# FFN output projections by seven block products, with the sums on GpSimd

### Which function is being tuned?

```python
def swiglu(x, w_in, w_out):
    a, b = jnp.split(x @ w_in, 2, axis=-1)
    return (jax.nn.silu(a) * b) @ w_out

for l in range(DEPTH):                                   # DEPTH = 2
    sh1, sc1, g1, sh2, sc2, g2, sh3, sc3, g3 = ada_mod(c, p['w_ada'][l], p['b_ada'][l])
    x = x + 0.5 * (1.0 + g1) * swiglu(modulate(x, p['ln_g'][l, 0], sh1, sc1), w_ffn1_in, w_ffn1_out)
    n = modulate(x, p['ln_g'][l, 1], sh2, sc2)
    mix, ckv, kpe, s = token_mixer(n, pos, p, l, ...)    # linear attention and latent attention
    x = x + (1.0 + g2) * mix
    x = x + 0.5 * (1.0 + g3) * swiglu(modulate(x, p['ln_g'][l, 2], sh3, sc3), w_ffn2_in, w_ffn2_out)
y = rmsnorm(x, p['final_g'])
```

### What was edited?

The ports become 6, 6, 6 and 4. In the first three, a pair of output tiles (an "out item", four to a port) is computed by seven block products of three 128-channel chunks each, in place of eight; the fourth port stays plain. That needs sums T_1 to T_4 of blocks of h, made per two pairs, mostly on GpSimd (add and low half) with the rounding on ScalarE, and sums of output weights on VectorE (`s_in_pair`, `s_late`). The low halves of three of an out item's four weight slots (a, b and c, 128x768 each) are made on GpSimd, except where the next item is a pair (all on VectorE) and for slot c of a port's first out item. The sums of weights have a second buffer, `s_u`. Loads of the next weights wait for the low halves in slots a and d as well. The results are put together and added to x in `out_item`. The core of the diff:

```diff
-PORT = (8, 8, 6)
-PBASE = (0, 8, 16)
-FFN_U = 2 * NFF + 3 * DC
+PORT = (6, 6, 6, 4)
+PBASE = (0, 6, 12, 18)
+NPORT, LASTP = len(PORT), len(PORT) - 1
+NOUT = DC // 2
+IBASE = (0, 10, 20, 30)
...
+OUT_WY = ((4, 5), (2, 3))
+HBLK = (B11, B21, B22, T_2, T_1, T_3, T_4)
...
+            def lo_a(n, half):
+                pool.wait_ge(hia_done, n + 1)
+                pool.tensor_tensor(w_lo[0][:, 0:2 * half, :],
+                                   raw[0][:, 0:2 * half * P].rearrange("p (c m) -> p c m", m=P),
+                                   w_hi[0][:, 0:2 * half, :].bitcast(F32), ALU.subtract).then_inc(a_ready, 1)
+            def lo_b(n, half):
+                pool.wait_ge(hib_done, n + 1)
+                pool.tensor_tensor(w_lo[1][:, 0:2 * half, :], s_t[:, 0:2 * half, :],
+                                   w_hi[1][:, 0:2 * half, :].bitcast(F32), ALU.subtract).then_inc(b_ready, 1)
+            def lo_c(n, half):
+                pool.wait_ge(hic_done, n + 1)
+                pool.tensor_tensor(w_lo[3][:, 0:2 * half, :], s_u[:, 0:2 * half, :],
+                                   w_hi[3][:, 0:2 * half, :].bitcast(F32), ALU.subtract).then_inc(c_ready, 1)
+            def h_sum(i, jj, out, a, b):
+                if jj:
+                    sum_low(pool, i, jj - 1)
+                pool.tensor_tensor(out[:], a[:], b[:], ALU.subtract).then_inc(hts2_done if i == T_2 else hts_done, 1)
+            def h_sum_low(i, jj, j):
+                sum_split(pool, i, jj)
+                pool.tensor_tensor(hb_lo[i][j][:], t_sum[i][:], hb_hi[i][j][:].bitcast(F32), ALU.subtract)\
+                    .then_inc(htl2_ready if i == T_2 else htl_ready, 1)
+            def even_sum(l, f, p, c):
+                n, jj = item(l, f, p, c), couple(l, f, p, c)
+                pool.wait_ge(hf1_done, n + 1)
+                if jj:
+                    sum_made(pool, T_2, jj - 1)
+                h_sum(T_1, jj, t_sum[T_1], g1[0], g0[0])
+            def odd_sums(l, f, p, c):
+                n, jj = item(l, f, p, c), couple(l, f, p, c)
+                pool.wait_ge(hf1_done, n + 1)
+                h_sum(T_3, jj, t_sum[T_3], g1[1], g1[0])
+                if c < PORT[p] - 1:
+                    sum_made(pool, T_1, jj)
+                    h_sum(T_2, jj, t_sum[T_2], g1[1], t_sum[T_1])
+                sum_made(pool, T_2, jj)
+                h_sum(T_4, jj, t_sum[T_4], g0[1], t_sum[T_2])
+            def odd_lows(l, f, p, c):
+                jj, j = couple(l, f, p, c), c // 2
+                if c < PORT[p] - 1:
+                    h_sum_low(T_2, jj, j)
+                h_sum_low(T_3, jj, j)
+                h_sum_low(T_4, jj, j)
+            def ffn(l, f):
+                for p in range(LASTP):
+                    for c in range(items(p)):
+                        if c >= first_pair(p) and c + 1 >= PORT[p] and c + 1 < items(p):
+                            n, half = seven(l, f, p, c) + 1, chunks(p, c + 1)
+                            lo_a(n, half)
+                            if c == PORT[p] - 1:
+                                h_sum_low(T_1, couple(l, f, p, c), c // 2)
+                            lo_b(n, half)
+                            if c >= PORT[p]:
+                                lo_c(n, half)
+                        elif c % 2 and c < PORT[p] and c >= first_pair(p):
+                            h_sum_low(T_1, couple(l, f, p, c), c // 2)
+                        if c < PORT[p]:
+                            if c % 2 == 0:
+                                even_sum(l, f, p, c)
+                            else:
+                                odd_sums(l, f, p, c)
+                                if c < first_pair(p):
+                                    h_sum_low(T_1, couple(l, f, p, c), c // 2)
+                                odd_lows(l, f, p, c)
...
+            def h_sums(l, f, p, c, which):
+                jj = couple(l, f, p, c)
+                for i in which:
+                    sum_made(act, i, jj)
+                    act.copy(hb_hi[i][c // 2][:], t_sum[i][:]).then_inc(hth_done, 1)
...
+                def out_first(p, c):
+                    n, k, jj = item(l, f, p, c), seven(l, f, p, c), couple(l, f, p, c - 1)
+                    w, y = banks_wy(p, c)
+                    half, z = chunks(p, c), BZ[n % 2]
+                    early, late = range(half - 1), range(half - 1, half)
+                    pe.wait_ge(b_ready, k + 1)
+                    pe.wait_ge(c12_done, k - 1)
+                    sum_low(pe, T_1, jj)
+                    product(1, 0, h_rows(p, T_1), w, True).then_inc(p5_mm, 1)
+                    ada_part(p, c)
+                    pe.wait_ge(chain_out, 3 * k + 1)
+                    if jj:
+                        sum_low(pe, T_2, jj - 1)
+                    product(1, half, h_rows(p, T_2), z, False, early)
+                    pe.wait_ge(c11_done, k - 1)
+                    product(0, half, h_rows(p, B21), y, True, early)
+                    sum_low(pe, T_2, jj)
+                    product(1, half, h_rows(p, T_2), z, False, late).then_inc(p6_mm, 1)
+                    pe.wait_ge(h0_ready, n)
+                    product(0, half, h_rows(p, B21), y, True, late).then_inc(p2_mm, 1)
...
+                for p in range(NPORT):
+                    for c in range(first_pair(p), items(p)):
+                        n, k = item(l, f, p, c), seven(l, f, p, c)
+                        new = p == 0 and c == PL
+                        first_out = c == PORT[p]
+                        z, half = BZ[n % 2], chunks(p, c)
+                        w, y = banks_wy(p, c)
+                        follows = after(p, c)
+                        if first_out:
+                            out_first(p, c)
+                        else:
+                            if new:
+                                tokens(T_2)
+                            pe.wait_ge(b_ready, k + 1)
+                            pe.wait_ge(chain_out, 3 * k + 1)
+                            product(1, half, operand(p, c, T_2), z, False).then_inc(p6_mm, 1)
+                            if new:
+                                tokens(T_1)
+                                pe.wait_ge(hf1_done, n0 + 1)
                             else:
+                                pe.wait_ge(c12_done, k - (c >= PORT[p]))
+                            product(1, 0, operand(p, c, T_1), w, True).then_inc(p5_mm, 1)
+                            ada_part(p, c)
                         if new:
                             tokens(T_3)
+                        if first_out:
+                            sum_low(pe, T_3, couple(l, f, p, c - 1))
                         pe.wait_ge(c_ready, k + 1)
                         pe.wait_ge(chain_out, 3 * k + 2)
+                        product(3, 0, operand(p, c, T_3), z, False).then_inc(p7_mm, 1)
+                        if follows:
+                            one(*follows)
                         else:
                             out_begin()
                         if new:
                             tokens(T_4)
+                        if first_out:
+                            sum_low(pe, T_4, couple(l, f, p, c - 1))
                         pe.wait_ge(d_ready, k + 1)
                         pe.wait_ge(chain_out, 3 * k + 3)
+                        product(2, 4 * (n % 2), operand(p, c, T_4), z, False).then_inc(p4_mm, 1)
+                        if first_out:
+                            pe.wait_ge(h1_ready, h1_count(l, f, p, c - 1))
                         pe.wait_ge(c22_done, k + 1)
+                        product(3, half, operand(p, c, B22), w, False).then_inc(p3_mm, 1)
+                        if follows and (p, c + 1) != (p, PORT[p]):
+                            two(*follows)
...
+            def out_second(m, src, done):
+                dve.scalar_tensor_tensor(out=x[:, m, HALF:SEQ], in0=src[:, 0:HP1], scalar=mod_g[:, m, 0:1],
+                                         in1=x[:, m, HALF:SEQ], op0=ALU.mult, op1=ALU.add)
+                y_steps[0] += 1
+                dve.tensor_tensor(ytmp[:], src[:, HP1:HALF].rearrange("p (i t) -> p i t", t=DSEQ),
+                                  mod_g[:, m, 1:NS].unsqueeze(2).broadcast_to((P, NDEC, DSEQ)), ALU.mult)\
+                    .then_inc(yt_step, 1)
+                dve.wait_ge(yt_step, y_steps[0])
+                xs = x[:, m, SEQ:NT].rearrange("p (i t) -> p i t", t=DSEQ)
+                dve.tensor_tensor(xs, xs, ytmp[:], ALU.add).then_inc(done, 1)
+            def out_item(l, f, p, c):
+                n, k = item(l, f, p, c), seven(l, f, p, c)
+                a, b, z = g0[n % 2], g1[n % 2], bank[BZ[n % 2]]
+                w, y = (bank[i] for i in banks_wy(p, c))
+                m, d = 2 * (c - PORT[p]), ada_item(l, f, p, c)
+                plain_next, at = c + 1 == items(p), unit(l, f, p, 2 * c + 2)
+                half = chunks(*after(p, c))
+                dve.wait_ge(p2_mm, n + 1)
+                dve.wait_ge(chain_out, 3 * k + 1)
```

(145 more changed lines are left out.)

683 lines of the change are left out of this document (345 added, 338 removed).

### What did one profiled run look like?

One profiled execution on the slowest core, in us unless ns is written; L12 is line 12 of the kernel. 1 busy time (PEld: TensorE's weight loads), 2 busy tenths in 40 slices (PEclk: granted clock), 3 DMA queues, 4 the chain that ended last, 5 costly groups with the idle time before them and its releaser, 6 DMA issues.

```text
span 2601.6 us, 42179 instructions
## 1 busy us (share of the span) xinstructions
PE 2513.9 (97%) x17052; PEld 2356.7 (91%) x17052; DVE 1523.7 (59%) x2623; ACT 1074.4 (41%) x1823; POOL 385.2 (15%) x160
## 2 busy tenths in 40 slices
PE   7999999999899999999999999999999999999998
PEld 4899999999778899999998999999988798999997
DVE  5746636634853773755677365466356638647374
ACT  5433424433553541433454244244235526425243
POOL 0020110332111002020200202022312010200203
PEclk9999999999899999999999999999999999999999
DMA  6443424221421342433424244232216111312222
GB/s 256 150 143 114 162 95 149 98 95 58 152 78 34 113 146 98 147 129 114 146 98 163 98 146 138 90 106 95 82 33 190 39 50 52 103 58 97 82 75 96
DMA packets 83566, 283.84 MB, mean 109 GB/s; under 512 B 9936, under 2 KB 14960, under 8 KB 82864
## 3 DMA queue, kind: packets, MB, share of 16 engines
q1 hardware_dynamic: 76976, 263.80, 29.9%
q10 hardware_dynamic: 6400, 17.37, 2.3%
HBM read 274.68 MB, written 6.46 MB: 108 GB/s over the span
## 4 chain that ended last, share of the span: by engine, by line
PE 85%; DVE 8%; issue 3%; ACT 2%; DMA 1%; SPq 0%; ACTq 0%; DVEq 0%
PE bank L1139 13%; PE bank L1141 12%; PE bank L1140 12%; PE bank L1101 12%; PE bank L1102 12%; PE bank L1103 12%; PE bank L1111 2%; DVE t_lo L1781 1%; PE bank L1391 1%; PE bank L1642 1%; DMA araw<-in_wada 1%; PE bank L1613 1%; PE bank L1359 1%; PE bank L1361 1%; PE bank L1360 1%
## 5 line engine op out<-in xcount | busy, mean ns | idle before, releaser
L1139 PE MATMUL bank<-t_hi,w_hi 128*128 128x320 f32 x2400 | 750.7, 313 | 16.2 <-ACT g L730 9.3
L1141 PE MATMUL bank<-t_hi,w_lo 128*128 128x320 f32 x2400 | 742.5, 309 | 0.0
L1140 PE MATMUL bank<-t_lo,w_hi 128*128 128x320 f32 x2400 | 741.9, 309 | 0.0
L522 POOL TENSOR_TENSOR w_lo<-raw,w_hi 128x1024 fp32r<-128x1024 f32 x156 | 385.0, 2473 | 2185.0 <-ACT w_hi L541 2185.0
L1139 PEld LDWEIGHTS bank<-t_hi,w_hi 128*128 128x128 f32 x2400 | 451.6, 188 | 71.8 <-issue 64.3
L1140 PEld LDWEIGHTS bank<-t_lo,w_hi 128*128 128x128 f32 x2400 | 451.3, 188 | 0.0
L1141 PEld LDWEIGHTS bank<-t_hi,w_lo 128*128 128x128 f32 x2400 | 451.3, 188 | 0.0
L1101 PE MATMUL bank<-h_hi,w_hi 128*128 128x320 f32 x1408 | 436.7, 310 | 0.9 <-DVE h_lo L2091 0.9
L1103 PE MATMUL bank<-h_hi,w_lo 128*128 128x320 f32 x1408 | 435.1, 309 | 0.0
L1102 PE MATMUL bank<-h_lo,w_hi 128*128 128x320 f32 x1408 | 435.0, 309 | 0.0
L541 ACT CAST w_hi<-raw 128x1024 fp32r<-128x1024 f32 x176 | 183.8, 1048 | 320.3 <-PE bank L1103 266.6
(11 more groups left out here) (282 smaller groups left out, 4016.6 us busy)
## 6 DMA issues: line engine op xcount, KB each, us to landing
raw<-in_wmain SPq DMA_DIRECT2D x336, 512.0 KB, 3.6
araw<-in_wada SPq DMA_DIRECT2D x144, 512.0 KB, 4.5
x<-in_xT SPq DMA_DIRECT2D x1, 2560.0 KB, 14.9
pk_t<-in_pastkT SPq DMA_DIRECT2D x10, 256.0 KB, 3.9
pv<-in_pastv SPq DMA_DIRECT2D x10, 256.0 KB, 4.9
s_s<-in_s ACTq DMA_DIRECT2D x4, 512.0 KB, 5.1
glas<-s_s ACTq DMA_DIRECT2D x4, 512.0 KB, 3.6
uk_t<-in_ukT ACTq DMA_DIRECT2D x2, 1024.0 KB, 6.2
```

The lines of the kernel that those rows point to most:

```text
L522: pool.tensor_tensor(w_lo[slot][:], raw[slot % 2][:].rearrange("p (c m) -> p c m", m=P), w_hi[slot][:].bitcast(F32), ALU.subtract).then_in ...
L1139: pe.matmul(out, hi, t_hi[i][:, c, :], start=first and c == 0, stop=False, skip_group_check=True)
L1140: pe.matmul(out, hi, t_lo[i][:, c, :], start=False, stop=False, skip_group_check=True)
L1141: mm = pe.matmul(out, lo, t_hi[i][:, c, :], start=False, stop=(c == 3), skip_group_check=True)
```

### What were the times without the change?

| what | us |
|---|---|
| device time, median of 3 runs | 2605.49 (2604.93 to 2606.4) |
| the profiled execution: its time, its span | 2603.59, 2601.6 |
| TensorE (PE) busy | 2513.9 (97%) |
| weight loads of TensorE (PEld) busy | 2356.7 (91%) |
| VectorE (DVE) busy | 1523.7 (59%) |
| ScalarE (ACT) busy | 1074.4 (41%) |
| GpSimd (POOL) busy | 385.2 (15%), 160 instructions |
| chain that ended last | PE 85%, DVE 8%, issue 3% |

### What was predicted before the run?

TensorE was taken to bound the kernel where the change acts; 2605 - 63 (fewer matmuls) + 47 (out items) + 25 (last items) + 30 (steps to out items) = 2644 us, predicted as 2645 us, between 2575 and 2705.

### Did it help?

Change in run time: +5.5%.

The kernel got slower: 2748.91 us (median of 4 runs, 2745.76 to 2752.31) against 2605.21 us, a ratio of 1.055 (95% interval 1.0537 to 1.0562), or +144 us.

What follows compares the result with a forecast made beforehand.

Steps and rivals of the forecast that it cites:

- TensorE saves 63 us: Out items: seven products for eight on 48 items drop 432 matmuls, worth 63 us; an item takes 9.2 us, not 10.5.
- Two engines as one resource: Out items: GpSimd's low halves (5.4 us) and VectorE's SBUF-only operations (5.1 us) add up; 36 items give back 47 us.
- Sums of h in the stages of pairs cost nothing: Pair stages: the sums of h were left at nothing, though they may cost some.
- Last items of a port 25 us: Last out item of a port: VectorE makes three full low halves beside its sums; 12 items give back 2.1 us each.
- steps from pairs to out items 30 us: At 12 steps from pairs to out items, the last h's chain takes about 2.5 us more than TensorE's work hides.
- The strongest way to the other side: Out items run at TensorE's pace, half of 63 us goes to the steps: about 2575 us; chance of faster 0.22.

### Why was the prediction right in direction and wrong in size?

It forecast slower, 2645 us (2575 to 2705); 2749 us was measured. The main cause is the one it named: VectorE's operations on two SBUF inputs and GpSimd's operations that read SBUF exclude each other. With GpSimd's added work replaced by clears, which write and read nothing, the kernel took 2591 us in place of 2749 us. That is 158 us, and the forecast had 47 us for it. What of the 158 us may belong to GpSimd's slowness is said below.

- *TensorE saves 63 us, an out item falls to 9.2 us.* Right: with the weights' low halves cleared, middle out items took 9.24 us, and TensorE had 432 matmuls less.
- *Two engines as one resource: 10.5 us an item, 1.3 us given back by 36 items, 47 us.* This step failed, in its size. The price of an item was taken as VectorE's operations on SBUF alone (5.1 us) plus GpSimd's low halves (5.4 us), as if VectorE's other operations, those with an input in PSUM, ran beside GpSimd's. But VectorE's operations follow one another in program order in every timeline: one that waits for GpSimd's reading to end also holds up the PSUM adds and all else behind it. In a middle item VectorE was busy 6.8 us beside clears. Beside GpSimd's three subtractions (5.65 us) it was busy 10.9 us. So about 4.1 of the 5.65 us came on top of VectorE's work, only some 1.5 us overlapped, and the item took 11.45 us. As a mean over the items, VectorE's blocked operations lasted about 4.0 us longer than the same ones beside a clear (one low half 1.4 us, two adds to x of 0.6 us each, an update of x 0.5 us, four sums of weights 1.0 us). Clearing these low halves alone gave back 111 us, the measured size of the term put at 47 us (some 18 us of it in the last items of the ports, which that term did not count). Against the run with them cleared the first item of a port lost 2.8 us (12.3 to 15.1 in most ports), the two middle ones 2.2 us each, and the last 1.5 us.
- *Sums of h in the stages of pairs cost nothing.* Failed, and the term was put at nothing without a reason: clearing them alone gave back 57 us. A 128x320 sum took GpSimd 0.9 us in which VectorE's two-input operations were shut out, and eight such operations of GpSimd fall on two pairs in which VectorE had little rest. In the FFN without modulation steps about every second pair took 13.8 us in place of 12.4. The three FFNs with modulation steps hide most of that in their 13.5 us pairs. About a third of the gain lay in the stretches up to the first seven-product pair of each FFN. A small part may be GpSimd's slowness: making the clears take 0.58 us in place of 0.37 cost 4 us. At that rate the sum's 0.89 us would make some 11 us of the 57 (an estimate from these two runs; longer clears were not tried).
- *Last items of a port 25 us, steps from pairs to out items 30 us.* The mechanism holds, the sizes were somewhat high: with GpSimd's added operations reading nothing the last item still took 10.6 us and the first 11.0 us in most ports, against 9.2 us, 12 x 1.4 = 17 us and 12 x 1.8 = 22 us.
- *The strongest way to the other side, 2575 us, if the two engines fit into each other's waits.* They do not: in a middle item each GpSimd operation met a two-input operation of VectorE. Even with no reading at all the kernel took 2591 us: -63 + 17 + 22 = -24 us, of which 15 us were measured; the start, where the first seven-product pair ended at 98.8 us against 89.4 us before, is the size of the rest.

One reading in the prediction was loose: VectorE was not idle in the 2.42 us of its undisturbed GpSimd subtraction. It ran an update with one input in PSUM, in that update's usual 0.55 us (331.48 us of the trace before), which fits the mechanism.

Two rivals were put to the test. GpSimd's slowness is not what makes the low halves dear: clears in 24 pieces took 1.50 us each, and the kernel took 2636 us, as with clears of 0.74 us (2638 us); the last 0.35 us up to the subtraction's 1.85 us were not tried. VectorE's own work is not it either: with the three low halves moved onto VectorE and the next load kept early, the kernel took 2661 us, 88 us less, although VectorE had 132 operations of 0.95 us more. It then set the pace at 9.9 us an item.

TensorE's clock is a part of the loss and not a rival to it. In a first out item TensorE stood idle for 1.67 us up to 279.44 us, and from 281 to 284 us its granted clock was 0.5 (1.2 of 2.4 GHz); with everything cleared no such fall follows at that place. From the mean granted clocks and spans of the two profiles (0.975 of 2743.6 us and 0.983 of 2588.5 us) this comes to at most some 25 of the 158 us, an estimate. Middle items ran at 1.00 and still took 11.45 us.

The Trainium skill, in "SBUF — State Buffer", section "Who interferes with whom", states that a VectorE instruction with two SBUF inputs contends with a GpSimd instruction that reads SBUF, and not with one that only writes. The traces agree: a subtraction of 384 columns took 2.2 us beside a GpSimd subtraction and 0.55 us beside a GpSimd clear, and an add with one input in PSUM took 0.47 us beside a GpSimd subtraction.

Open: the late start of the first FFN (some 10 us). Moving the extra modulation step to two other places changed the time by 2 us, within the spread of the runs. How the change would do with the sums of h on VectorE as well was not tried.

### What carries over to other kernels?

Work moved from VectorE to GpSimd is only relief if one of the two does not need the shared reading: GpSimd writes without reading, or VectorE has an input in PSUM. Otherwise price it as VectorE's whole busy time plus GpSimd's, less what truly overlaps: here 6.8 and 5.65 us made 10.9 us. A low half that took VectorE 0.95 us became 1.85 us on GpSimd that held VectorE for up to 1.65 us. Before blaming an engine's speed, replace its operation by one that reads nothing, first whole and then in pieces that take about as long: here the first run split 111 us off, and the second showed that they were not the engine's speed.

### What did the runs show of the hardware that was not expected?

- GpSimd gets in between VectorE operations that stand back to back: at 296.92 us it starts while VectorE's operation of 296.50 us is ending, and VectorE's next two-input operation, from 296.97 us, lasts 2.20 us in place of 0.55. The waiting time counts as busy time in the profile, so VectorE's 74% are not all work.
- A GpSimd clear of 128x768 took 0.74 us and the same in 24 pieces 1.50 us; the subtraction took 1.85 us.
- In the variants with low halves on VectorE, the order of two sums of weights against one low half, at the same work, was worth 61 us (2722 to 2661 us), since the next load waits for them.
